# A two-layer mLSTM and attention trunk: other order of loads, splits and evictions at two passages

**Profile.** The page is one execution under the profiler, slowest core; times in us unless marked ns, Lnnn a source line. Parts: engine busy times, 40 slices in busy tenths (PEclk is TensorE's granted clock), DMA queues, the critical chain, the costliest instruction groups (busy, mean ns, idle before and its releaser), DMA issues.

```text
span 3029.9 us, 52822 instructions
## 1 busy us (share of the span) xinstructions
PE 2894.0 (96%) x21149; PEld 2751.7 (91%) x21149; DVE 1693.6 (56%) x2201; ACT 1186.1 (39%) x1558; POOL 273.3 (9%) x327
## 2 busy tenths in 40 slices
PE   4999999989999899999999999899999999999897
PEld 4999999988998899999999999789989889898686
DVE  7899999985564566566542322435444344444522
ACT  5444444444553333344221221334333343433422
POOL 3100000000001111222100022000000000000121
PEclk9999999999999999999999999899999999999998
DMA  4344434445564354444452222322222222222222
GB/s 158 119 147 141 150 137 141 152 163 200 208 217 155 132 170 144 151 152 159 162 205 97 83 83 96 118 87 74 89 74 89 87 73 90 73 88 89 115 96 83
DMA packets 75972, 382.39 MB, mean 126 GB/s; under 512 B 9696, under 2 KB 10848, under 8 KB 47232
## 3 DMA queue, kind: packets, MB, share of 16 engines
q1 hardware_dynamic: 55536, 277.98, 26.2%
q0 software_dynamic: 20160, 103.35, 9.9%
q10 hardware_dynamic: 208, 0.14, 0.0%
HBM read 319.86 MB, written 61.57 MB: 126 GB/s over the span
## 4 chain that ended last, share of the span: by engine, by line
PE 89%; DVE 3%; ACT 1%; issue 1%; DMA 1%; POOL 0%; ACTq 0%; SPq 0%; DVEq 0%; POOLq 0%
PE mm L1791 42%; PE mm L1833 13%; PE mm L1884 10%; PE ax L1884 7%; PE ax L1791 6%; PE ax L1980 3%; PE ax L2036 3%; PE mm L1901 1%; PE ax L2148 1%; PE ax L1833 1%; PE mm L1912 1%; PE mm L1824 0%; ACT w_hi L657 0%; DVE w_lo L1131 0%; PE ax L2201 0%
## 5 line engine op out<-in xcount | busy, mean ns | idle before, releaser
L1791 PE MATMUL mm<-xh,w_hi 128*128 128x264 f32 (+1 forms) x2848 | 735.9, 318 | 25.0 <-DVE xl L1143 20.6
L1791 PE MATMUL mm<-xl,w_hi 128*128 128x264 f32 (+1 forms) x2848 | 731.6, 316 | 0.0
L1791 PE MATMUL mm<-xh,w_lo 128*128 128x264 f32 (+1 forms) x2848 | 729.3, 316 | 0.0
L1791 PEld LDWEIGHTS mm<-xh,w_hi 128*128 128x128 f32 x2848 | 472.3, 190 | 63.3 <-issue 14.3
L1791 PEld LDWEIGHTS mm<-xh,w_lo 128*128 128x128 f32 x2848 | 469.8, 190 | 33.1
L1791 PEld LDWEIGHTS mm<-xl,w_hi 128*128 128x128 f32 x2848 | 470.4, 190 | 31.3
L657 ACT ACTIVATE w_hi<-w_raw 128x2048 fp32r<-128x2048 f32 x165 | 315.5, 1912 | 426.2 <-PE mm L1791 386.8
L1131 DVE TENSOR_TENSOR w_lo<-w_raw,w_hi 128x2048 fp32r<-128x2048 f32 x165 | 377.9, 2290 | 158.1 <-ACT w_hi L657 158.1
L1833 PE MATMUL mm<-x_high,w_hi 128*128 128x264 f32 x1088 | 224.7, 288 | 3.4 <-DVE gr_f L1422 3.4
L1833 PE MATMUL mm<-x_high,w_lo 128*128 128x264 f32 x1088 | 221.9, 285 | 0.0
L1833 PE MATMUL mm<-x_low,w_hi 128*128 128x264 f32 x1088 | 221.2, 284 | 0.0
(11 more groups left out here) (326 smaller groups left out, 5555.9 us busy)
## 6 DMA issues: line engine op xcount, KB each, us to landing
w_raw<-in_weights_dram SPq DMA_DIRECT2D x165, 1024.0 KB, 4.9
w_raw<-in_slots_dram SPq DMA_DIRECT2D x120, 512.0 KB, 3.6
xm_scratch<-pad POOLq DMA_DIRECT2D x32, 264.0 KB, 3.1
xc_whole<-xc_scratch SPq DMA_DIRECT2D x8, 1056.0 KB, 6.9
xm_whole<-xm_scratch SPq DMA_DIRECT2D x8, 1056.0 KB, 4.9
qk_scratch<-qkv POOLq DMA_DIRECT2D x8, 1056.0 KB, 11.7
qk_whole<-qk_scratch POOLq DMA_DIRECT2D x8, 1056.0 KB, 5.3
xc_load<-xc_scratch POOLq DMA_DIRECT2D x32, 264.0 KB, 3.6
```

Source lines behind the costliest of these rows:

```text
L1791: i = pe.matmul(ps[:, at:at + n], w, v[:, t0:t0 + n], start=first and k == 0, stop=last and k == 2)
```

**Old kernel.**

| what | value |
| --- | --- |
| median of 3 runs | 3035.95 us (3031.24 to 3037.56) |
| profiled execution: its time, its span | 3031.41 us, 3029.9 us |
| TensorE (PE) busy | 2894.0 us, 96% of the span |
| VectorE, ScalarE, GpSimd busy | 1693.6, 1186.1, 273.3 us |
| PE's share of the chain that ended last | 89% |
| split of a whole weight block on VectorE (L1131), rounding on ScalarE (L657), mean | 2290 ns, 1912 ns |
| granted TensorE clock, 640 to 660 and 925 to 945 us | 1.00, 1.00 |
| granted TensorE clock, 670 to 690 and 985 to 1010 us | 0.74, 0.80 |

**Task.**

```python
proj = xn @ w_in                                  # 2048 -> 3 x 4096
x_m, o_pre, z = jnp.split(proj, 3, axis=-1)
x_c = silu(causal_conv(x_m, conv_w, conv_b))
q, k = xc_h @ w_q, xc_h @ w_k                     # per head, 512 -> 256 each
v = xm_h @ w_v                                    # per head, 512 -> 512
gates = q @ gw_q + k @ gw_k + v @ gw_v + b_gate   # 8 input gates, 8 forget gates
lf = log_sigmoid(gates[..., 8:])
...
h = h * sigmoid(o_pre)                            # then a norm, a skip, silu(z), w_out
```

**Change tried.** At the first passage, the first weight block of head 0 is loaded in two halves, each as soon as its own part of the buffer is free, and `xc` of head 0 between them, ahead of the last stores; `xc` is rounded ahead of the weight block, and split inside the last pair. In the first attention head, the first gate tile is evicted ahead of a weight rounding; the third gate block goes to another PSUM buffer, `ax[0]`, and no longer waits for the gate rows; the transposes of `a` come after nine of its sixteen tiles; q and k are rounded and split ahead of the gate rows; `negm` is stored and loaded ahead of `floor`; three score roundings come ahead of the last gate eviction. Tiles are laid out otherwise in memory.

```diff
@@ SP
+            def load_half(j):
+                sp.dma_start(raw[j], weights[0, :, j * SLOT:(j + 1) * SLOT]).then_inc(raw_ready[j], 16)
+            def load_first():
+                sp.wait_ge(t_pool, 2 * PAIRS - 1)
+                load_half(0)
+                sp.wait_ge(prod_done, prod(PAIRS - 1, 1) + 1)
+                for i in range(2):
+                    sp.wait_ge(res_stored[i], 32)
+                load_x(0, xcr, xc_d, xcr_loaded)
+                sp.wait_ge(slot_lo, prod(PAIRS - 1, 4) + 1)
+                load_half(1)
             def load_head(h):
                 first = isinstance(h, int) and h == 0
-                if first:
-                    sp.wait_ge(slot_lo, prod(PAIRS - 1, 4) + 1)
-                load(h * 2, 0)
...
+                if not first:
+                    load(h * 2, 0)
...
                 if not (isinstance(n, int) and n == PAIRS - 1):
                     load_pair(n + 1)
+                else:
+                    load_first()
@@ GpSimd
-            pool.wait_ge(grow, 12)
+            pool.wait_ge(grow, 9)
+            pool.dma_start(negm_d, gr["negm"][:, :]).then_inc(grow_stored, 16)
+            pool.wait_ge(grow_stored, 16)
+            load_negm(0)
             pool.wait_ge(gexp, 3)
-            pool.dma_start(negm_d, gr["negm"][:, :]).then_inc(grow_stored, 16)
             pool.dma_start(floor_d, gr["floor"][:, :]).then_inc(grow_stored, 16)
             pool.wait_ge(grow_stored, 32)
-            load_negm(0)
             load_floor(0)
@@ ScalarE
+            high_xc(0)
             act.wait_ge(prod_done, prod(PAIRS - 1, 4) + 1)
             round_w(0, 0)
-            high_xc(0)
...
-            round_w(A2_0 + 2, 0)
-            round_w(A2_0 + 3, 1)
             act.wait_ge(v_tr, AH * NS)
             act.wait_ge(qk_stored, AH * 16)
             act.wait_ge(gate_mm, AH * NJ)
             o_gate(0, 0, 0, ax[0], False)
+            round_w(A2_0 + 2, 0)
             o_gate(0, 0, 1, ax[1], False)
+            round_w(A2_0 + 3, 1)
+            round_qk(0)
             gates()
-            round_qk(0)
-            o_gate(0, 0, 2, mm[1])
+            o_gate(0, 0, 2, ax[0])
...
+            for j in range(3):
+                round_w2(0, j)
             o_gate(0, 0, 3, mm[0])
-            for j in range(NS):
+            for j in range(3, NS):
                 round_w2(0, j)
@@ VectorE
+                if not more:
+                    low_xc(0)
                 dve.wait_ge(prod_done, prod(n, 5) + 1)
...
             low_w(0, 0)
-            low_xc(0)
             c21(PAIRS - 1, 3)
...
             low_w(A2_0 + 3, 1)
+            low_qk(0)
             dve.wait_ge(gexp, 2)
...
+            dve.tensor_scalar(gr["negm"][:, :], gr["M"][:, :], -1.0, None, ALU.mult).then_inc(grow, 1)
             dve.tensor_tensor(gr["m"][:, :], gr["B"][:, :], gr["M"][:, :], ALU.add).then_inc(grow, 1)
-            dve.tensor_scalar(gr["negm"][:, :], gr["M"][:, :], -1.0, None, ALU.mult).then_inc(grow, 1)
...
-            low_qk(0)
             exponents(0)
@@ TensorE
             gates()
-            pe.wait_ge(grow, 2)
-            block_a(A2_0 + 2, 0, mm[1])
+            pe.wait_ge(ot_ready, 1)
+            block_a(A2_0 + 2, 0, ax[0], range(0, 9))
             a_columns()
+            block_a(A2_0 + 2, 0, ax[0], range(9, KT))
+            pe.wait_ge(ot_ready, 3)
             for j in range(3):
                 scores_a2(0, j)
             pe.wait_ge(grow, 12)
```

More of the change, by code:

```diff
@@ L58, in prod @@
         return n * PRODUCTS + (HK + i)
+    FIRST_LOADS = [HK // 4] * 4
     def ring(c, i):
@@ L180, in hybrid_trunk @@
         v2, vl = sb_split("v", [P, NS, DV], s2)
-        OTs = [sb(f"ot{i}", [P, CT, T], scope=s2) for i in range(2)]
-        aT = sb("aT", [P, NS, AH], scope=s2)
+        OTs = [sb("ot0", [P, CT, T], scope=s2)]
         s2g = ExitStack()
         gr = {n: sb(f"gr_{n}", [AH, T], scope=s2g)
-              for n in ("ig", "f", "abs", "e", "lf", "B", "a", "M", "negm", "m", "floor", "one")}
+              for n in ("floor", "m", "negm", "M", "a", "B", "lf", "one", "ig", "e", "abs", "f")}
         s2g.close()
+        OTs.append(sb("ot1", [P, CT, T], scope=s2))
         EW, EWl = sb_split("w", [P, E_OFF[NS]], s2)
@@ L191, in hybrid_trunk @@
         zgb = [sb(f"zg_load{i}", [P, T], scope=s2) for i in range(2)]
+        aT = sb("aT", [P, NS, AH], scope=s2)
         negm_b = sb("negm_b", [P, T], scope=s2)
@@ L347, in load_x @@
                 sp.dma_start(flat(dst[:, :, :]), src[:, ds(h * (CT * T), CT * T)]).then_inc(loaded, 16)
+            def load_half(j):
[9 more added lines that the diff above has]
+                load_half(1)
             def load_head(h):
                 first = isinstance(h, int) and h == 0
-                if first:
-                    sp.wait_ge(slot_lo, prod(PAIRS - 1, 4) + 1)
-                load(h * 2, 0)
[L354 to L360, removed]
+                if not first:
+                    load(h * 2, 0)
+                    sp.wait_ge(qkv_mm, h * (2 * QT + CT) - CT)
+                    if isinstance(h, int) and h == AH - 1:
+                        sp.wait_ge(last_stored, 32)
+                    else:
+                        for i in range(2):
+                            sp.wait_ge(res_stored[i], h * 64 + 32)
+                    load_x(h, xcr, xc_d, xcr_loaded)
                 if first:
@@ L653, in round_w @@
                     return
-                act.wait_ge(w_raw_ready[par_], b * 8 + (16 - 8 * par_))
+                if isinstance(b, int) and b == 0:
+                    for j in range(2):
+                        act.wait_ge(raw_ready[j], 16 * (FIRST_LOADS[j] + PAIRS + 1))
+                else:
+                    act.wait_ge(w_raw_ready[par_], b * 8 + 8 * par_)
                 if not (isinstance(b, int) and b < 2):
@@ L786, in pair, with high_xc @@
                     round_slot(n, c, 9)
+            def high_xc(h):
+                act.wait_ge(xcr_loaded, h * 16 + 16)
+                act.activation(flat(xch[:, :, :]), flat(xcr[:, :, :]), ACT.Copy, scale=0.5).then_inc(xmc_hi, 1)
             for n in range(4):
@@ L796, in _ @@
             NJ = 2 * QT + CT
-            def high_xc(h):
-                act.wait_ge(xcr_loaded, h * 16 + 16)
-                act.activation(flat(xch[:, :, :]), flat(xcr[:, :, :]), ACT.Copy, scale=0.5).then_inc(xmc_hi, 1)
             def high_xm(h):
@@ L853, in gates @@
                 act.activation(gr["e"][:, :], gr["e"][:, :], ACT.Ln, bias=1.0).then_inc(gexp, 1)
-                act.wait_ge(grow, 9)
+                act.wait_ge(grow, 10)
                 act.activation(gr["floor"][:, :], gr["m"][:, :], ACT.Exp, scale=-1.0).then_inc(gexp, 1)
@@ L1319, in pair, with low_xc @@
                     low_slot(n, c, 9)
+            def low_xc(h):
+                dve.wait_ge(xmc_hi, h * 2 + 1)
+                dve.scalar_tensor_tensor(out=flat(xcl[:, :, :]), in0=flat(xcr[:, :, :]), scalar=0.5,
+                                         in1=flat(xch[:, :, :]).bitcast(F32), op0=ALU.mult, op1=ALU.subtract).then_inc(xmc_lo, 1)
             for n in range(4):
@@ L1329, in _ @@
             NJ = 2 * QT + CT
[L1331 to L1334, removed]
             def low_xm(h):
@@ L1412, in _, with low_qk @@
             take_v(AH - 1, range(NS))
+            def low_qk(h):
+                dve.wait_ge(qk_hi, h + 1)
+                dve.tensor_tensor(flat(qkl[:, :, :]), flat(qk2[:, :, :]), flat(qkh[:, :, :]).bitcast(F32), ALU.subtract).then_inc(qk_lo, 1)
             dve.wait_ge(gacc_ready, AH + 1)
@@ L1444, in _ @@
             dve.wait_ge(grow, 12)
-            def low_qk(h):
-                dve.wait_ge(qk_hi, h + 1)
-                dve.tensor_tensor(flat(qkl[:, :, :]), flat(qk2[:, :, :]), flat(qkh[:, :, :]).bitcast(F32), ALU.subtract).then_inc(qk_lo, 1)
             def low_v(h):
```

**Forecast.** The prediction took TensorE, busy for 96% of the span, to bound the kernel, so only its waits could be won. Gains of 9 + 2 + 6 = 17 us took 3036 to 3019 us, range 3010 to 3028.

**Outcome.** New time over old: 0.9938, so faster.

| | before | after |
| --- | --- | --- |
| median, first comparison (5 runs each) | 3035.95 us (3031.24 to 3037.56) | 3013.06 us (3012.13 to 3018.93) |
| ratio after to before | | 0.9938, 95% interval 0.9927 to 0.9949 |
| span of the profiled execution | 3029.9 us | 3010.7 us |

The change makes the kernel faster. The ratio stands for 18.8 us of 3036 (its interval for 15.5 to 22.2 us); the spans differ by 19.2 us. The plain difference of the medians, 22.9 us, is less to be trusted: 21 runs of the kernel before, in a later comparison, lay between 3029.3 and 3037.6 us.

What follows compares the result with a forecast made beforehand.

Steps and rivals of the forecast that it cites:

- The first passage gains 9 us: Before the first q,k,v tile: some 8 us of the 8.7 us wait go, and 1 us of the slow start.
- a slow start of about 1.7 us: TensorE, behind each wait: about 1.7 us more, from a block taking 13.46 us behind a wait against 11.72 us later.
- a net gain of about 2 us: First attention head, third gate block to scores: 3.4 us and its slow start go, 2.7 us fall to about 0.7 us.
- a new wait of 5 us: Transposes of `a`, after nine of sixteen tiles: row ready at about 971 us, transposes due near 966, with a slow start.
- At the denominators 6 of the 8.8 us go: Before the denominators: three roundings move ahead of the eviction; one eviction, one weight rounding and two score roundings stay.
- The strongest way to no gain: Load of q and k lands late, holds the transposes about 15 us more, the last wait stays: about 3040 us.

**Why the prediction was right, and where a term was off.**

The forecast was 3019 us (3010 to 3028), 17 us less than before; measured were 3013.06 us and a ratio of 0.9938, which is 18.8 us (15.5 to 22.2). The main cause is that TensorE, the engine that bounds the kernel, lost most of two waits of close to 9 us: the one before the first q,k,v tile fell from 8.7 to 0.5 us, the one before the denominators from 8.8 to 2.1. With the first passage alone changed the kernel was 10.9 us faster, with the attention head alone 8.8 us. That the sum came out so close is in part luck: 9 + 2 + 6 us were forecast, and 9.7, 0.7 and 6.7 us were measured at the same three places, so one term that was too large and two that were too small cancel.

1. *The first passage gains 9 us, as loads and splits move into the last product.* Right: TensorE's wait before the first q,k,v tile fell from 8.7 to 0.5 us, and the stage up to the first gate block of the attention got 9.7 us shorter. The place of the loads carries it. With the early loads and the old order of the splits the wait was 2.1 us; with the new order of loads and splits, but all loads issued late, it was 11.1 us, longer than before the change. The Trainium skill, page "DMA: Bandwidth & Descriptors", section "Rules for kernel authors", advises to issue a DMA early, compute, and wait on its semaphore late. The trace agrees: the first weight half was issued at 651.4 us and not at 666.4, under products that TensorE was working on anyway.

2. *A wait also costs a slow start of about 1.7 us.* Right in kind and mostly in size: behind the 8.7 us wait two tiles took 8.0 us at a granted clock of 0.74, behind the 0.5 us wait 6.1 us at 1.00. The Trainium skill, page "TensorE: Matmul & The Clock Gate", section "HAM oscillation — how this bites in real kernels", describes a kernel whose waits for data let TensorE's clock fall back, so that the stretch behind each wait starts cold. The trace agrees, with 1.8 us here. One size for every wait was too simple: behind the new wait of 5.1 us the slow start cost 2.3 us (step 3).

3. *Between the first gate block and the scores, a net gain of about 2 us: 3.4 us and 2.7 us of waiting go, a new wait of 5 us comes at the transposes of the a row.* The waits came as forecast: 5.1 us at the transposes, 0.7 us before the scores. The terms named there (3.4 + 1.7 + 2.0 - 5 - 1.7) give 0.4 us; 2 us come out only with the slow start behind the 2.7 us wait, which did go (the scores took 4.05 us and not 5.60). The net gain was mis-sized all the same: from the first gate block to the end of the scores it was 0.7 us, and to their start a loss of 0.8 us. The slow start behind the new wait cost more than the 1.7 us taken for it: the seven tiles behind it took 7.4 us at a granted clock of 0.69, where 42 matmuls at the rate of an undisturbed block (96 in 11.72 us) take 5.1. With the 6.8 us of the nine tiles ahead of the wait, the block was worked on for 14.2 us, more than the 13.46 us behind its old wait. That the new wait was on the path is shown: with the transposes moved behind the whole block it vanished, and the denominators began 3.5 us earlier after the first gate block.

4. *At the denominators 6 of the 8.8 us go, since three roundings move ahead of the eviction of the fourth gate tile.* Right: the wait is 2.1 us. With this order alone put back it was 8.8 us again, and the kernel took 3021.93 us, 8.9 more than the changed one.

5. *The strongest way to no gain, a late load of q and k that holds the transposes some 15 us longer,* did not come about in that size: the split of q and k ran from 956.7 to 959.1 us, and the `a` row was ready at 961.9. Its path is there, though. ScalarE waited 4.2 us for the load of q and k (landed at 954.7 us) before it rounded them and went on with the gate rows, so the load held the `a` row up as much as VectorE's split of q and k did. The forecast of 5 us counted the split only.

The trace shows 16.5 us for the touched stages and 19.2 us between the two spans. The other 2.7 us lie in equal code that ran faster in one execution than in the other, above all a stretch of 1506 matmuls (186.06 and 184.56 us) that started at a granted clock of 0.82 in the one and 1.00 in the other behind equal waits. The measured median lies 6 us under the forecast one, but no run shows an effect of the change behind that: the ratio's interval holds the forecast 17 us.

**What to carry to other kernels.**

Where one engine bounds a kernel at 96% busy, look for its few long single waits at the seams between stages, and ask for each which load or which in-order neighbour instruction it hangs on: here one load behind a store, and three roundings behind an eviction. Move the load first: an order of loads, roundings and splits that relies on early data made the wait longer (11.1 against 8.7 us) when the data came late. When an instruction is moved up on TensorE, check when its operand is ready: moving the transposes up to the ninth tile made a new wait of 5.1 us.

**What the runs showed of the hardware that was not expected.**

The slow start didn't need a long wait: behind a wait of 3.1 us the 24 matmuls of the first scores took 5.61 us, behind one of 0.7 us 4.05 us. And it isn't the same each time: the 40 matmuls of the last values in the first head, equal in all kernels and each time behind a wait of 2 to 3.2 us, took from 4.91 to 7.96 us in eight executions. The granted clock goes with it: 1.00 at 4.91 us (wait 2.0 us), 0.74 at 6.46 and 6.47 us (waits of 2.7 and 2.1), and 0.58 to 0.60 in the five of 7.75 us and more (waits of 3.0 to 3.2). So the longest waits had the slowest starts, but 2.0 and 2.1 us of waiting were followed by times 1.6 us apart. A difference of 2 or 3 us that stands behind a wait can't be put down to a change from one trace alone.
